# The decay gate's low-rank product in four column groups, and its bias moved to ScalarE

**Trace summary.** One profiled execution on the slowest core, in us unless ns is written; L12 is line 12 of the kernel. 1 busy time (PEld: TensorE's weight loads), 2 busy tenths in 40 slices (PEclk: granted clock), 3 DMA queues, 4 the chain that ended last, 5 costly groups with the idle time before them and its releaser, 6 DMA issues.

```text
span 582.9 us, 13413 instructions; the slowest of 8 cores (577.4 to 582.9 us)
## 1 busy us (share of the span) xinstructions
PE 522.0 (90%) x5104; PEld 349.5 (60%) x5104; DVE 276.6 (47%) x568; ACT 281.1 (48%) x511; POOL 259.6 (45%) x269
## 2 busy tenths in 40 slices
PE   1799339899979979999999999999999999999983
PEld 1486116588634744857676766757584857676751
DVE  3347026655224254646455554547364636454350
ACT  4253033466404436464646564654556464645530
POOL 4390333335332545353635444544545353635341
PEclk9999759999979979999999999999999999999988
DMA  7999999594021342215322232322322315212010
GB/s 189 171 171 187 172 205 203 74 157 80 1 73 72 91 119 46 93 40 98 56 67 88 57 100 56 98 58 84 73 82 50 103 33 91 55 45 76 1 46 36
DMA packets 42384, 52.45 MB, mean 90 GB/s; under 512 B 31425, under 2 KB 31553, under 8 KB 42322
## 3 DMA queue, kind: packets, MB, share of 16 engines
q1 hardware_dynamic: 37858, 34.79, 22.8%
q0 software_dynamic: 4464, 16.81, 18.5%
HBM read 52.67 MB, written 8.39 MB: 105 GB/s over the span
## 4 chain that ended last, share of the span: by engine, by line
PE 79%; DMA 7%; DVE 4%; POOL 4%; issue 3%; ACT 1%; SPq 0%; DVEq 0%; POOLq 0%; ACTq 0%
PE pb L339 26%; PE pb L328 25%; PE po L433 20%; DMA xn<-x 4%; DMA wi_v<-w_in 2%; PE pb L382 1%; PE po L399 1%; PE pb L350 1%; PE pb L408 1%; PE po L396 1%; DVE bo L751 1%; DMA wreg<-x 1%; POOL xr L944 1%; ACT t L617 1%; PE pb L357 1%
## 5 line engine op out<-in xcount | busy, mean ns | idle before, releaser
L930 POOL TENSOR_TENSOR usg<-usg,t 128x1024 f32<-128x1024 f32 x16 | 37.7, 2355 | 55.2 <-DVE t L785 55.2
L328 PE MATMUL pb<-wi_bg,hT 128*128 128x512 bf16 x256 | 61.8, 397 | 0.0
L328 PE MATMUL pb<-wi_v,hT 128*128 128x512 bf16 x256 | 60.6, 389 | 1.1 <-DMA wi_v<-w_in 1.1
L339 PE MATMUL pb<-hT,wi_au 128*128 128x128 bf16 x1024 | 59.8, 219 | 0.0
L339 PE MATMUL pb<-hT,wi_ag 128*128 128x128 bf16 x1024 | 59.8, 219 | 0.0
L339 PEld LDWEIGHTS pb<-hT,wi_ag 128*128 128x128 bf16 x1024 | 58.4, 98 | 0.3
L328 PE MATMUL pb<-wi_av,hT 128*128 128x512 bf16 x256 | 57.9, 379 | 0.0
L339 PEld LDWEIGHTS pb<-hT,wi_au 128*128 128x128 bf16 x1024 | 57.8, 98 | 0.0
L433 PE MATMUL po<-wreg,aoT 128*128 128x512 bf16 x208 | 50.6, 387 | 2.0 <-POOL aoT L935 1.5
L907 POOL TENSOR_TENSOR edk<-cs 128x256 f32<-128x256 f32 (+1 forms) x48 | 43.9, 944 | 18.4 <-DVE cs L710 18.4
L944 POOL TENSOR_TENSOR xr<-xr,t 128x1024 f32<-128x1024 f32 x16 | 37.6, 2352 | 27.4 <-DVE t L795 27.4
(11 more groups left out here) (150 smaller groups left out, 893.2 us busy)
## 6 DMA issues: line engine op xcount, KB each, us to landing
xr<-x SPq DMA_DIRECT2D x16, 512.0 KB, 4.0
out<-xr SPq DMA_DIRECT2D x16, 512.0 KB, 2.9
xn<-x SPq DMA_DIRECT2D x12, 512.0 KB, 4.3
wreg<-w_out POOLq DMA_DIRECT2D x2, 2048.0 KB, 24.8
wreg<-x SPq DMA_DIRECT2D x4, 512.0 KB, 7.3
wi_v<-w_in POOLq DMA_DIRECT2D x2, 1024.0 KB, 16.6
wi_bg<-w_in POOLq DMA_DIRECT2D x2, 1024.0 KB, 28.7
wi_av<-w_in POOLq DMA_DIRECT2D x2, 1024.0 KB, 30.6
```

Of the source, the lines that this page charges most:

```text
L328: ins = te.matmul(pt[:, :], lhsT=hT[:, c, :], rhs=wi[what][:, c, :], start=(c == 0), stop=(c == 7))
L339: ins = te.matmul(pt[:, j * 128:(j + 1) * 128], lhsT=wi[what][:, c, j * 128:(j + 1) * 128], rhs=hT[:, c, :], start=(c == 0), stop=(c == 7))
L930: ge.tensor_tensor(out=uT[:, :, :], in0=uT[:, :, :], in1=t1, op=ALU.mult).then_inc(s_u1, 1)
```

**Starting point.**

| | before |
|---|---|
| median of 3 runs | 584.83 us |
| profiled execution, its time | 583.93 us |
| its span, slowest core | 582.9 us |
| PE (TensorE matmul) busy | 522.0 us (90%) |
| ACT (ScalarE) busy | 281.1 us (48%) |
| DVE (VectorE) busy | 276.6 us (47%) |
| POOL (GpSimd) busy | 259.6 us (45%) |
| chain that ended last | PE 79%, DMA 7% (xn<-x 4%, wi_v<-w_in 2%), DVE 4%, POOL 4% |

**Computes.**

```python
h = rmsnorm(x, pre_g)
z = jnp.einsum('bsd,de->bse', h, w_in)            # 1024 -> 6160
a_u, a_v, a_gate, b_q, b_k, b_v, b_gate, b_lr = jnp.split(z, cuts, axis=-1)   # b_lr: 16 columns
...
gate_logit = b_lr @ w_a2 + b_a2                   # 16 -> 512
log_a = jax.nn.log_sigmoid(gate_logit) / 16.0     # decay of the linear attention, 4 heads x 128
o = gla_chunked(q, k, v, log_a)
...
y = jnp.einsum('bse,ed->bsd', mixed, w_out)
return x + rmsnorm(y, post_g)
```

**Patch.** The weight tile of lr is padded with zeros from 16 to 32 columns. The eight matmuls go to four groups of 32 output partitions, two matmuls in each, so that `plr` holds four partial sums. ScalarE copies all 128 partitions, and the gate product contracts over 128 rows: `wa2x` holds four copies of `w_a2`, 32 rows apart, with zeros between. The bias is negated once and added by ScalarE inside Exp, in one instruction per head.

```diff
-    b_a2 = nc.dram_tensor("b_a2", [1, 512], F32, kind="ExternalInput").ap()
+    b_a2 = nc.dram_tensor("b_a2", [128, 4], F32, kind="ExternalInput").ap()
-    wi = {k: sb("wi_" + k, [128, 8, n], BF16) for (k, c0, n) in WBLOCKS}
+    wi = {k: sb("wi_" + k, [128, 8, max(n, 32)], BF16) for (k, c0, n) in WBLOCKS}
-    wa2x = sb("wa2x", [32, 512], BF16)
+    wa2x = sb("wa2x", [128, 512], BF16)
+    nba2 = sb("nba2", [128, 4], F32)
-    lrx = sb("lrx", [32, 128], BF16)
+    lrx = sb("lrx", [128, 128], BF16)
...
-        sy.dma_start(out=vg[0:16, 0:512], in_=w_a2[:, :]).then_inc(ld_wa2, 16)
-        sy.dma_start(out=vg[16:17, 0:512], in_=b_a2[:, :]).then_inc(ld_ba2, 16)
+        sy.dma_start(out=nba2[:, :], in_=b_a2[:, :]).then_inc(ld_ba2, 16)
+        sy.wait_ge(s_zero, 1)
+        for g in range(4):
+            sy.dma_start(out=vg[32 * g:32 * g + 16, 0:512], in_=w_a2[:, :]).then_inc(ld_wa2, 16)
...
         def low_rank(t):
+                te.wait_ge(s_wlr, 1)
             for c in range(8):
-                ins = te.matmul(plr[0:16, 0:128], lhsT=wi["lr"][:, c, :], rhs=hT[:, c, :], start=(c == 0), stop=(c == 7))
+                g = 32 * (c % 4)
+                ins = te.matmul(plr[g:g + 32, 0:128], lhsT=wi["lr"][:, c, :], rhs=hT[:, c, :], start=(c < 4), stop=(c >= 4), skip_group_check=True,
+                                tile_position=(0, g))
...
-                ins = te.matmul(pgl[:, h * 128:(h + 1) * 128], lhsT=wa2x[0:17, h * 128:(h + 1) * 128], rhs=lrx[0:17, :], start=True, stop=True)
+                ins = te.matmul(pgl[:, h * 128:(h + 1) * 128], lhsT=wa2x[:, h * 128:(h + 1) * 128], rhs=lrx[:, :], start=True, stop=True)
...
-            se.copy(out=lrx[0:16, :], in_=plr[0:16, 0:128]).then_inc(s_lrx, 1)
+            se.copy(out=lrx[:, :], in_=plr[:, 0:128]).then_inc(s_lrx, 1)
...
-            se.activation(out=flat(cs_[t]), in_=pgl[:, :], func=AF.Exp, scale=-1.0).then_inc(s_eg, 1)
+            for h in range(4):
+                ins = se.activation(out=cs_[t][:, h, :], in_=pgl[:, h * 128:(h + 1) * 128], func=AF.Exp, scale=-1.0, bias=nba2[:, h:h + 1])
+            ins.then_inc(s_eg, 1)
...
-        ve.wait_ge(ld_wa2, 16)
+        ve.wait_ge(ld_wa2, 64)
+        ve.tensor_copy(out=wa2x[:, :], in_=vg[:, 0:512]).then_inc(s_cast, 1)
         ve.wait_ge(ld_ba2, 16)
-        ve.tensor_copy(out=wa2x[0:17, :], in_=vg[0:17, 0:512]).then_inc(s_cast, 1)
+        ve.tensor_scalar(out=nba2[:, :], in0=nba2[:, :], scalar1=-1.0, scalar2=None, op0=ALU.mult).then_inc(s_cast, 1)
...
-                if k in keys:
+                if k == "lr" and k in keys:
+                    ge.memset(wi[k][:, :, n:2 * n], 0.0).then_inc(s_wlr, 1)
+                    ge.dma_start(out=wi[k][:, :, 0:n], in_=w_in[:, 8 * offset[k]:8 * (offset[k] + n)].rearrange("p (c n) -> p c n", n=n)).then_inc(ld_w[k], 16)
+                elif k in keys:
...
-        ge.memset(mhalf[:, :], -0.5).then_inc(s_zero, 1)
-        ge.memset(lns_t[:, :], LNS)
-        ge.memset(lrx[:, :], 1.0).then_inc(s_zero, 1)
+        ge.memset(vg[:, 0:512], 0.0).then_inc(s_zero, 1)
+        ge.memset(mhalf[:, :], -0.5)
+        ge.memset(lns_t[:, :], LNS).then_inc(s_zero, 1)
```

More of the change, by code:

```diff
@@ L195, in build_nc @@
     ld_hT, ld_boT, ld_kd = sem("hT_transposed"), sem("boT_transposed"), sem("kd_transposed")
+    s_wlr = sem("lr_padding")
     s_zero, s_cast, s_wTf, s_Q = sem("zeroed"), sem("casts"), sem("wT_masked"), sem("Q_halves")
@@ L617, in square_y @@
             se.activation(out=t2[:, :], in_=po[:, :], func=AF.Square, accum_out=stat[:, 32:33]).then_inc(s_ssy, 1)
-        se.wait_ge(s_zero, 1)
+        se.wait_ge(s_zero, 2)
         se.activation(out=stat[:, 39:40], in_=mhalf[:, 0:1], func=AF.Exp)
@@ L625, in act_program @@
         copy_lr(0)
+        se.wait_ge(s_cast, 3)
         log_decay(0)
@@ L1036 @@
     shared = dict(
-        pre_g=pc(f(pre_norm_g)[0]), w_in=relayout_w_in(f(w_in)[0]), w_a2=f(w_a2)[0], b_a2=f(b_a2)[0].reshape(1, 512),
+        pre_g=pc(f(pre_norm_g)[0]), w_in=relayout_w_in(f(w_in)[0]), w_a2=f(w_a2)[0], b_a2=np.ascontiguousarray(f(b_a2)[0].reshape(4, 128).T),
         ln_g=pc(f(a_ln_g)[0]), ln_b=f(a_ln_b)[0].reshape(1, D), w_s=np.ascontiguousarray(f(a_w_s)[0].transpose(2, 0, 1)).reshape(128, 1024), b_s=f(a_b_s)[0].reshape(1, 1024),
```

**Effect.** Run time went up by 1.2%.

The changed kernel takes 590.77 us (median of 6 runs) against 584.66 us for the kernel before, timed beside it. The ratio is 1.0122, with a 95% interval of 1.0099 to 1.0145: slower by about 7 us. Some runs fall into a slower state of the chip (613 and 663 us among those of the kernel before); without them the medians are 590.77 and 584.17 us, and every ratio, and every time from here on, is of the runs that are left. The profiled execution shown here took 593.06 us.

What follows compares the result with a forecast made beforehand. The prediction took TensorE as the bound from tile 4 on, with transfers setting the chain until 78 us. It summed 584.8 - 3.6 + 1.5 = 582.7 us and predicted 582.8 us, range 579.5 to 588.0.

Steps and rivals of the forecast that it cites:

- ScalarE's longer Exp: End of a tile, well ahead of its reader: counted as nothing from tile 4 on, some tenths in the first tiles.
- ScalarE's cost: Gate's Exp: one of 597 ns becomes four of about 254 ns each, 0.42 us more per tile.
- TensorE's saving: Low-rank product in tiles 4 to 15: 0.55 us falls to about 0.25, some 0.3 us a tile, 3.6 us.
- The gate product was counted as unchanged: Gate product on TensorE: keeps four matmuls of 128 columns; its deeper contraction adds no streaming.
- the expected gain: Tiles 4 to 15: some 0.3 us saved in each by the shorter low-rank product, 3.6 us.
- The start: Low-rank weights in 1,024 small pieces ahead of v0's transfer in GpSimd's queue: 1 to 3 us extra, counted as 1.5.
- The way to slower that was named: Small pieces cost 6 us or more before v0, groups hardly overlap and save 1 us: 590 us; no separate chance.

**Why the prediction was wrong.**

The forecast was 582.8 us, a small gain, within 579.5 to 588.0; measured were 590.77 us.

**The main cause.** In tiles 4 to 15 the gate's Exp became four instructions that read a bias from a tile. They reach Ln 1.24 us after the first one starts, where the single Exp took 0.69. This stands on the path that ends in VectorE's `kdT`, the decayed keys, for which the score matmuls wait. That path had only 0.06 us of room: in the kernel before, `kdT` was done 0.30 us ahead of the scores, of which 0.24 us pass even where TensorE stands waiting. Four such Exps alone, put into the kernel before, took a tile from 31.16 to 31.63 us and the time to 588.48 us (1.0082 times before). The changed kernel with a single Exp, the bias again a row of the gate product, took 583.28 us (0.9996).

**The step that failed: ScalarE's longer Exp was put at nothing, because "this work lies at the end of a tile, well ahead of its reader".** ScalarE's 48% of busy time says nothing about this. The decays go from Exp and Ln through VectorE's scan, GpSimd's differences and ScalarE's next Exp; then the engines' own orders put the statistics of v, the norm of y and the keys behind them. Some 20 us of a tile of 31.7 pass from the first Exp until `kdT` is done. Over the kernels whose path binds, the time of a tile followed the time from Exp to Ln: 31.08 us at 0.69, 31.27 at 0.87, 31.63 at 1.23. Before the change TensorE's own order took 31.16 us, just over the 31.08 of that path. The wait was invisible, and so was the lack of room.

**The size of ScalarE's cost was also too low.** It was put at 0.42 us a tile, from a copy of 254 ns without a bias; it was 0.55. One Exp of 128 columns took 283 ns without and 369 with a bias tile. The Trainium skill, "ScalarE: Activation LUTs", section "What ACT_TABLE_LOAD costs", states that a per-partition pointer operand adds about 93 ns; the 86 ns here agree to 7 ns.

**TensorE's saving was right in its mechanism, too small in size, and mostly lost in waiting.** The forecast took TensorE as the bound from tile 4 on and counted 0.3 us a tile for the low-rank product; from its first matmul to the scores it took 0.55 us before and 0.23 with the groups. The gate product was counted as unchanged; it became 0.20 us cheaper (shown below). But the path to `kdT` does not hold the low-rank product of the next tile, so the saving mostly made TensorE wait sooner. With the column groups kept, a single Exp and the low-rank weights loaded in whole rows, a tile took 31.08 us, 0.08 less than before, and the time was 580.95 us (0.9960). With VectorE taking the keys before the norm of y, in the changed kernel as it is, the wait was gone and a tile took 30.64 us, 0.52 less than before; the time was 578.70 us (0.9917). That is where the expected gain had been held back; the four Exps lengthened no tile there.

**The start was sized about right.** It was put at 1.5 us. With one Exp in both, loading the low-rank weights in whole rows took the time from 583.28 us (0.9996) to 580.95 us (0.9960), so the small pieces cost about 2 us. Tile 4's scores started at 206.8 to 208.2 us, as the median of the cores, in three kernels with the small pieces, at 205.5 and 207.0 in two with whole rows, and at 204.6 to 205.6 in three with the old load; the cores of one kernel spread by 4 us or more there. The main loss is not here: whole rows in the changed kernel left it at 589.86 us.

**The way to slower that was named, 590 us, came near in its number and not in its reason; that is luck.** It had 6 us lost ahead of v0 and groups that hardly overlap. The groups overlap, and the scores of tile 4 were 2.6 us late in the median.

The sum on core 5 of both profiles: 2.1 us later at tile 4's scores, 0.9 us regained in the next step, 5.7 us in the ten steps from tile 5 to 15, and 1.5 us regained behind the last scores make 5.4, as its spans of 582.9 and 588.3 us have it. What was regained is a scatter between cores and not the change. The step into tile 5 takes the cores of the kernel before either 32.4 to 32.5 or 34.0 to 34.1 us, and those of the changed kernel either 33.0 to 33.2 or 34.5 to 34.6, 0.5 us more at either value; core 5 fell from the long one to the short one. Behind the last scores the cores of the kernel before take either 28.5 or 30.0 to 30.2 us, and those of the changed kernel either 28.5 to 28.6 or 30.2 to 30.4. In that stretch of core 5 the first eight output matmuls took 3.36 us before and 1.89 after. The granted clock from 565 to 569 us was 0.57 of full speed before, near the lower level of 1.2 GHz, after TensorE had waited 1.20 and 1.52 us; after the same two waits it was 1.00, the level of 2.4 GHz, from 572 to 576 us in the changed kernel. Still open: in the changed kernel the steps alternate between 31.63 and 31.82 us, while four Exps with a bias alone give a nearly steady 31.63.

**What to carry to other kernels.**

An engine at 48% can still hold the path that sets the time. Before adding work to it, follow its result to the instruction of the busiest engine that reads it, and read how long before that reader's start it is done; a reader that shows no wait may have no room left either. A shorter stretch on the busiest engine pays only until the next path binds, so look for that path first: here the change paid (578.70 us) only once two steps on VectorE were exchanged as well.

**What the runs showed of the hardware.**

- A bias from a tile made each instruction longer: 369 against 283 ns for an Exp over 128 columns, and 365 against 262 ns for the copy of 128x128 when it became an Identity with a bias. Over the four Exps this was two thirds of the 0.55 us. Other widths were not measured.
- Eight matmuls of 128x32 weights in four column groups, 128 columns each, took 0.23 us to the next product, against 0.55 us for eight of 128x16 weights in one group: 2.4 times as fast. The Trainium skill, "TensorEngine Tiling (Array Packing)", section "When to Use Tiling", gives a tiling of four for 32 columns; no run here showed the full four.
- The gate product became cheaper too, though it streams as many columns and contracts over 128 rows in place of 17. The profile before, and after it the same stretch of the changed kernel (TensorE's timelines):

```profile
309.41 3.74 PE L339 MATMUL pb<-hT,wi_ag 128*128 128x128 bf16 x64
313.08 0.39 PE L357 MATMUL pb<-lrx,wa2x 17*128 17x128 bf16 x4
313.40 3.63 PE L328 MATMUL pb<-wi_v,hT 128*128 128x512 bf16 x16
```

```profile
315.25 3.74 PE L345 MATMUL pb<-hT,wi_ag 128*128 128x128 bf16 x64
318.82 0.39 PE L367 MATMUL pb<-lrx,wa2x 128*128 128x128 bf16 x4
319.04 3.62 PE L334 MATMUL pb<-wi_v,hT 128*128 128x512 bf16 x16
```

  From the start of `ag` to that of v0 it is 3.99 us before and 3.79 after. Why the fuller contraction is the cheaper one here was not tried. These 0.20 us and the 0.32 of the low-rank product are the 0.52 us by which a tile got shorter where TensorE set it.
- The load of the low-rank weights in 1,024 small pieces landed 9.1 to 15.1 us after its issue, over the eight cores in three kernels (15.1 in the profile of the changed kernel shown here). In whole rows of 32 columns, twice the bytes, it took 6.4 to 9.8 us in two kernels, and 5.8 to 8.5 us in three with the old load of 16 columns.
